# Gate projection tiles moved in between the products of a bidirectional SSD scan

## The chip, the core and the metric

The kernel runs on one core of a Trainium2 chip. The metric is device time in microseconds (us) of one execution. Three runs of the kernel before took 1272.42 to 1273.92 us, with a median of 1272.43.

## The reference, cut to what matters

The model has two layers on a latent stream of 256 tokens and a context of 256 tokens, width 1024. The first layer mixes tokens by latent attention, the second by a bidirectional Mamba-2 scan (SSD); a SwiGLU network follows each. The change is in the second mixer. There the input projection gives a gate z (2048 features), the scan's inputs and the step sizes; z is used only behind the scan, as SiLU(z) times the scan's output y:

```
z, xbc, dt_raw = split(concat([hc, hx]) @ w_in)
xs, bm, cm = split(silu(dw_conv(xbc)))
w      = cb * decay * dt                  # per head, 128 x 128 inside a chunk
y_diag = w @ xs                           # 'diagonal'
states = bm' @ (to_end * xs)              # 'states'
y_off  = cm @ h_start * exp(cum)          # 'carried'
y      = y_diag + y_off (forward and backward) + d_skip * xs
out    = rms_norm(y * silu(z)) @ w_o
```

The latent tokens are two chunks of 128; 32 heads form four groups of eight. So the scan has eight pairs m of a group g and a chunk c, m = 2g + c.

## The kernel before, in words

Five instruction queues are written out by hand, one for each engine (TensorE `pe`, VectorE `dve`, ScalarE `act`, GpSimd `pool`, SyncE `sp` for the DMAs). Each runs strictly in the order of the code, and semaphores tie them together.

**Weights.** Every projection works on tiles of 128 output features: a block of weights of 128 x 1024 comes by DMA into one of four buffers `raw` (`load`, line 303). ScalarE rounds it to `w_hi` (`hi`, line 266), VectorE takes the rest as `w_lo = raw - w_hi` (`lo`, line 998), and TensorE makes three products of each of eight slices, 24 matmuls of 256 columns for a gate tile (`three` and `tile`, lines 1567 and 1573). The four buffers are a ring: `hi(n)` waits until tile n - 4 is used (`w_used`), `lo(n)` waits for `hi(n)`, `load(n)` for `lo(n - 3)`.

**The gate stage.** After the convolutions TensorE runs the 16 gate tiles (`z_tile`, line 1975), alternating between PSUM banks 4 and 5. ScalarE takes each out with SiLU (line 921) and then makes `hi` of the block four tiles on. VectorE runs the twelve `lo` for gate tiles 4 to 15 and four more for the output projection in one loop (line 1514).

**The scan.** For each m, GpSimd multiplies masks by step sizes (`mask_forward`, `backward`), weighs x (`weigh_x`) and adds the skip term (`skip`); ScalarE makes the mask of the other direction (`mask_backward`), the exponentials (`exps`) and the first state (`start_state`); VectorE makes the weights W (`undecayed`, `decayed`), sums states (`states`), scales the carried part (`carried`), adds the diagonal part to y (`add_diagonal`, line 1499) and multiplies by the gate (`gate`, line 1506). TensorE's loop (line 2056) issues, in step m: `states(m+2)` (L2014), `decay(m+2, 0)` (L2002), `diagonal(m)` into bank 4 (L2033), `decay(m+2, 1)` (L2002), the four transposes `to_features(m)` into bank 5 (L2042), and `carried(m+2)` (L2024). `to_features(m)` waits for `add_diagonal(m)`. VectorE's loop (line 1523) issues `decayed(m+1)`, `states(m+2)`, `undecayed(m+2)`, `add_diagonal(m)`, `gate(m)`, `carried(m+2)`. Ahead of the loops stand steps for m = 0 and 1, the prelude. GpSimd's `mask_forward(0)` waits until all 16 gate tiles are used (line 236), since the mask's buffer lies over the tiles' operand.

Of the kernel before, what the change touches and what calls it, by code (L numbers as in the profile page):

```python
# [39 lines left out]
GH = 8  # L40
# [94 lines left out]

STATE_TILES = (((0, 0), (1, 2), (2, 4)), ((0, 1), (1, 3), (3, 5)))


# [5 lines left out]
def program(nc, a, out):  # L146
# [9 lines left out]
    with ExitStack() as fixed:  # L156
# [61 lines left out]
        with ExitStack() as ph:  # L218
            et = misc


            cbf, cbb = X[:, :, 0:128], X[:, :, 128:256]
            with ExitStack() as ph2:
                H1h, H1l = (sb(f"ssd_h_{p}", [128, KD, TOK], f32r, ph2) for p in ("hi", "lo"))
                up = sb("conv_in", [128, 2, 2, 260], f32, ph2)
                dtw = sb("dt_work", [128, 6, 256], f32, ph2)
                dtT = sb("dt_T", [64, TOK], f32, ph2)
                BT = sb("B_T", [128, GROUPS, LAT], f32, ph2)
            with ExitStack() as ph2:
                xs2 = sb("xs", [128, 3, GW], f32, ph2)  # L230
                def squared(g):

                    return xtok[:, 2:4, GW * g:GW * g + GW]


                xsf = (T[:, 0, :], T[:, 1, :], tab[:, TAB["cos"]:NTAB], xs2[:, 0, :], xs2[:, 1, :], xs2[:, 2, :])
                hst = sb("state", [128, 2, 2, GW], f32, ph2)
                mk = sb("dtA_mask", [128, 2, GH, 128], f32, ph2)
                E = sb("decay", [128, GH, 128], f32, ph2)
                Y = sb("y_tok", [128, 4, GW], f32, ph2)  # L240
                W = sb("W", [128, 2, GH, 128], f32, ph2)
            with ExitStack() as ph2:
                Hyh, Hyl = (sb(f"y_{p}", [128, KI, LAT], f32r, ph2) for p in ("hi", "lo"))
            sb("ssd_space", [128, 12304], f32, ph)
            xtok = sb("x_tok", [128, 4, INNER], f32, ph)
            Bt = sb("B_tok", [128, 4, GROUPS, 128], f32, ph)
            CT = sb("C_T", [128, GROUPS, LAT], f32, ph)
            zs = sb("z_gate", [128, KI, LAT], f32, ph)
            dt = sb("dt", [128, 4, 64], f32, ph)
            dtA = sb("dtA", [128, 4, 64], f32, ph)  # L250

            w6 = sb("state_w", [128, 6, SH], f32, ph)

        with ExitStack() as ph:
            H2h, H2l = (sb(f"ffn1_h_{p}", [128, KD, LAT], f32r, ph) for p in ("hi", "lo"))
# [35 lines left out]
        st_cp, st_dec, st_sum, off_mm = (sem(x) for x in ("st_copied", "st_dec", "st_sum", "off_mm"))  # L291
        mk_f, mk_b, dec_mm, dec_exp, gb, gd, wf = (sem(x) for x in (
            "masked_forward", "masked_backward", "dec_mm", "dec_exp", "g_backward", "g_done", "w_f32"))
        off_rd, y_off = sem("off_read"), sem("y_off_done")
        dg_mm, dx, yx, y_done, yt_mm, yt_done = (sem(x) for x in (
            "diag_mm", "dx", "y_dx", "y_done", "yt_mm", "yt_done"))
# [122 lines left out]
        def _(pool):  # L419
# [79 lines left out]
            def mask_forward(m):  # L499

                g, c = divmod(m, 2)
                if m >= 1:
                    pool.wait_ge(dec_mm, 2 * m - 1)
                nc.gpsimd.tensor_tensor(mk[:, 0, :, :], tabv("le").unsqueeze(1).to_broadcast([128, GH, 128]),
                                        per_head(dtA[:, 2 + c, GH * g:GH * g + GH], 128), MUL).then_inc(mk_f, 1)

            def backward(m):
# [9 lines left out]
            def skip(m):  # L517
# [10 lines left out]
                y = Y[:, 2 * (g % 2) + c, :]  # L528
                nc.gpsimd.tensor_tensor(y, y, T[:, 7, :], ADD).then_inc(yx, 1)

            pool.wait_ge(w6_done, 3)
            pool.wait_ge(conv_ev, 20)
            pool.wait_ge(dt_dve, 12)
            pool.wait_ge(cb_done, 4)
            backward(0)
            weigh_x(0)
            pool.wait_ge(w_used, SO)
            mask_forward(0)
            weigh_x(1)
            backward(1)  # L540
            mask_forward(1)
            weigh_x(2)
            backward(2)
            mask_forward(2)
# [19 lines left out]
        def _(act):  # L564
# [350 lines left out]
                    conv(8 + 4 * i + u, XS + 4 * i + u, XS + u, u % 2, "x")  # L915
            act.wait_ge(cum_mm, 1)
            A(et[:, :], bank[6][:, 0:384], ACT.Exp).then_inc(cum_exp, 1)
            with act.Fori(0, 4) as i:
                for u in range(4):
                    act.wait_ge(w_used, ZS + 4 * i + u + 1)  # L920
                    A(zs[:, ds(4 * i + u, 1), :].rearrange("p o t -> p (o t)"), bank[4 + u % 2][:, 0:LAT], ACT.Silu).then_inc(conv_y, 1)
                    hi(ZS + 4 * i + u + 4, ZS + u + 4)


            def mask_backward(m):

                g, c = divmod(m, 2)
                if m >= 1:
                    act.wait_ge(dec_mm, 2 * m)
                for h in range(GH):  # L930
                    at = 32 + GH * g + h
                    last = A(mk[:, 1, h, :], tabv("ge"), ACT.Copy, scale=dtA[:, 2 + c, at:at + 1])
                last.then_inc(mk_b, 1)

            def start_state(e):
# [14 lines left out]
            def square_gated(g):  # L950
# [2 lines left out]
                act.wait_ge(dg_mm, 2 * g + 2)  # L953
                A(squared(g), zs[:, 4 * g:4 * g + 4, :].rearrange("p (a f) t -> p a (f t)", a=2), ACT.Square).then_inc(gate_sq, 1)

            act.wait_ge(dt_dve, 12)
            mask_backward(0)
            start_state(0)
            exps(0)
            mask_backward(1)  # L960
# [3 lines left out]
            for m in range(8):  # L964
                if m < 6:
                    start_state(m + 2)
                    exps(m + 2)
                if m < 5:
                    mask_backward(m + 3)
                if m in (2, 4, 6):  # L970
                    square_gated(m // 2 - 1)
            sqrt_table(3)
# [22 lines left out]
        def _(dve):  # L995
# [496 lines left out]
            def decayed(m):  # L1492
                dve.wait_ge(gd, m + 1)
                dve.wait_ge(dec_exp, 2 * m + 2)
                if m >= 2:
                    dve.wait_ge(dg_mm, m - 1)
                V.tensor_tensor(W[:, m % 2, :, :], E[:, :, :], T[:, 2:4, :].rearrange("p a (h q) -> p (a h) q", q=128), MUL).then_inc(wf, 1)

            def add_diagonal(m):
                g, c = divmod(m, 2)  # L1500
# [5 lines left out]
            def gate(m):  # L1506

                g, c = divmod(m, 2)
                dve.wait_ge(yt_mm, m + 1)
                z = zs[:, 4 * g:4 * g + 4, 128 * c:128 * c + 128]  # L1510
                V.tensor_tensor(z, bank[5][:, :].rearrange("p (f q) -> p f q", q=128), z, MUL).then_inc(yt_done, 1)

            undecayed(0)
            with dve.Fori(0, 4) as i:
                for u in range(4):
                    lo(ZS + 4 * i + u + 4, ZS + u + 4)
            states(0)
            decayed(0)
            carried(0)
            states(1)  # L1520
            undecayed(1)
            carried(1)
            for m in range(8):
                if m < 7:
                    decayed(m + 1)
                if m < 6:
                    states(m + 2)
                    undecayed(m + 2)
                add_diagonal(m)
                gate(m)  # L1530
                if m < 6:
# [32 lines left out]
        def _(pe):  # L1564
# [407 lines left out]
                    last = mm(bank[CB_BANK[c]][:, 128 * g:128 * g + 128], BT[:, g, cs], CT[:, g, cs], start=True, stop=True)  # L1972
                last.then_inc(cb_mm, 1)

            def z_tile(t, u):
                tile(ZS + t, ZS + u, bank[4 + u % 2][:, 0:LAT], lambda k: H1h[:, k, CTX:TOK],
                     lambda k: H1l[:, k, CTX:TOK], 0, 8, True, True).then_inc(w_used, 1)

            z_tile(0, 0)
            to_tokens(22, 0, 18)  # L1980
            to_tokens(23, 1, 19)
            z_tile(1, 1)
            for u in range(2, 4):
                pe.wait_ge(conv_y, 23 + u)
                z_tile(u, u)
            with pe.Fori(1, 4) as i:
                for u in range(4):
                    pe.wait_ge(conv_y, 23 + 4 * i + u)
                    z_tile(4 * i + u, u)

            def decay(m, d_):

# [1 line left out]
                if d_ == 0 and m >= 1:  # L1999
                    pe.wait_ge(dec_exp, 2 * m)  # L2000
                for b in range(2):
                    last = mm(bank[6 + b][:, :], tabv(("gt", "lt")[d_]), mk[:, d_, 4 * b:4 * b + 4, :].rearrange("p h q -> p (h q)"),  # L2002
                              start=d_ == 0, stop=d_ == 1)
                last.then_inc(dec_mm, 1)

# [20 lines left out]
            def diagonal(m):  # L2026
                g, c = divmod(m, 2)
                pe.wait_ge(wf, m + 1)
                if m:
                    pe.wait_ge(y_done, m)  # L2030
                for h in range(GH):
                    xs = slice(64 * h, 64 * h + 64)
                    last = mm(bank[4][:, xs], W[:, m % 2, h, :], xtok[:, 2 + c, GW * g + 64 * h:GW * g + 64 * h + 64], start=True, stop=True)  # L2033
                last.then_inc(dg_mm, 1)

            def to_features(m):
                g, c = divmod(m, 2)
                pe.wait_ge(y_done, m + 1)
                if m:
                    pe.wait_ge(yt_done, m)  # L2040
                for f in range(4):
                    last = nc.tensor.transpose(bank[5][:, 128 * f:128 * f + 128], Y[:, 2 * (g % 2) + c, 128 * f:128 * f + 128], tabv("ident"))  # L2042
                last.then_inc(yt_mm, 1)

            pe.wait_ge(conv_ev, 20)
# [10 lines left out]
            for m in range(8):  # L2056
                if m < 6:
                    states(m + 2)
                    decay(m + 2, 0)
                diagonal(m)  # L2060
                if m < 6:
                    decay(m + 2, 1)
                to_features(m)
                if m < 6:
                    carried(m + 2)
# [124 lines left out]
```

## Time and profile before

| | before |
|---|---|
| median of three runs | 1272.43 us |
| the profiled execution's own time | 1271.95 us |
| its span, first to last instruction | 1270.2 us |
| TensorE busy | 1172.1 us (92%) |
| VectorE, ScalarE, GpSimd busy | 863.5, 589.7, 223.7 us |
| mean granted TensorE clock | 0.971 of full |

All times inside the execution count from the start of the span. PE is TensorE, DVE VectorE, ACT ScalarE, POOL GpSimd, SP the queue that issues the DMAs. The granted clock is 1.00 at 2.4 GHz and 0.50 at 1.2 GHz; a stretch with both has a mean in between. A wait is put down to the instruction that released it. The gate stage lies at 843.6 to 893.6 us, the scan at 893.6 to 998.3 us.

### The profile page before, as it was taken

Reading aid. Unit: us, or ns where it says so; the run is one execution under the profiler, and the core shown is the slowest. Engines: PE = TensorE matmul, PEld = TensorE weight load, DVE = VectorE, ACT = ScalarE, POOL = GpSimd, SP = SyncE. Lnnn points to the kernel's source line nnn. Section 1 sums busy time; section 2 is a strip of 40 time slices with the busy share of each in tenths; the row PEclk is TensorE's granted clock in tenths of the full one; section 3 lists DMA queues with packets and bytes.
Section 4 is the critical chain, followed back from the end, with each engine's and each line's share of the span. In section 5 each row is a group of like instructions: output and inputs, shape, how many; then the busy total and the mean of one; then the engine's idle time right before and its main releaser. Section 6 shows DMA issues by size and latency. Waiting matters only on the chain.

```text
span 1270.2 us, 19422 instructions
## 1 busy us (share of the span) xinstructions
PE 1172.1 (92%) x6954; PEld 977.9 (77%) x6954; DVE 863.5 (68%) x1311; ACT 589.7 (46%) x986; POOL 223.7 (18%) x174
## 2 busy tenths in 40 slices
PE   5799999898999999999998799999888798999997
PEld 3577776688888888878888778889444697999996
DVE  0896888886887777756665778775678655555454
ACT  3657888634422232222223664455532445655542
POOL 0202444422000000000112000010787422000010
PEclk9899999999999999989999999999989798999998
DMA  9443222230765555544442142326200053665562
GB/s 380 179 134 114 84 70 81 99 135 1 244 204 183 196 198 187 176 169 160 166 135 67 44 128 70 99 67 199 67 0 1 1 166 100 199 198 182 155 184 76
DMA packets 48173, 168.19 MB, mean 132 GB/s; under 512 B 5232, under 2 KB 6512, under 8 KB 47856
## 3 DMA queue, kind: packets, MB, share of 16 engines
q1 hardware_dynamic: 48112, 167.38, 39.7%
q8 instruction: 38, 0.62, 0.2%
q14 instruction: 23, 0.19, 0.0%
HBM read 166.31 MB, written 1.05 MB: 132 GB/s over the span
## 4 chain that ended last, share of the span: by engine, by line
PE 77%; DVE 12%; ACT 4%; issue 3%; DMA 1%; POOL 1%; SPq 1%; DVEq 0%; ACTq 0%; POOLq 0%
PE bank L1569 23%; PE bank L1570 23%; PE bank L1571 23%; DVE w_lo L1004 2%; DVE scratch L1488 1%; DMA raw<-in_w_in 1%; PE bank L2002 1%; PE bank L2014 1%; DVE softmax_max L1175 1%; ACT w_hi L575 1%; PE bank L2024 1%; DVE scratch L1373 1%; DVE mla_h_lo L1195 1%; PE bank L2033 1%; DVE vec_weights L1081 1%
## 5 line engine op out<-in xcount | busy, mean ns | idle before, releaser
L1004 DVE TENSOR_TENSOR w_lo<-raw,w_hi 128x1024 fp32r<-128x1024 f32 (+1 forms) x226 | 270.6, 1200 | 179.8 <-ACT w_hi L575 179.6
L575 ACT ACTIVATE w_hi<-raw 128x1024 fp32r<-128x1024 f32 (+1 forms) x226 | 230.9, 1023 | 271.8 <-PE bank L1571 249.6
L1569 PE MATMUL bank<-ffn_h_lo,w_hi 128*128 128x256 f32 (+1 forms) x736 | 246.2, 335 | 8.2 <-DVE ffn_h_lo L1041 4.9
L1570 PE MATMUL bank<-ffn_h_hi,w_hi 128*128 128x256 f32 (+1 forms) x736 | 245.3, 333 | 0.0
L1571 PE MATMUL bank<-ffn_h_hi,w_lo 128*128 128x256 f32 (+1 forms) x736 | 245.3, 333 | 0.0
L1569 PEld LDWEIGHTS bank<-ffn_h_lo,w_hi 128*128 128x128 f32 x736 | 140.5, 191 | 23.8 <-issue 5.2
L1570 PEld LDWEIGHTS bank<-ffn_h_hi,w_hi 128*128 128x128 f32 x736 | 140.6, 191 | 14.5
L1571 PEld LDWEIGHTS bank<-ffn_h_hi,w_lo 128*128 128x128 f32 x736 | 140.5, 191 | 14.4
L434 POOL TENSOR_TENSOR scratch<-scratch 128x512 f32<-128x512 f32 (+1 forms) x24 | 37.4, 1559 | 602.8 <-ACT scratch L584 602.8
L1569 PE MATMUL bank<-ffn_hidden_lo,w_hi 128*128 128x256 f32 (+1 forms) x374 | 124.3, 332 | 5.7 <-DVE ffn_hidden_lo L1333 5.7
L1569 PE MATMUL bank<-ssd_h_lo,w_hi 128*128 128x256 f32 (+2 forms) x360 | 120.7, 335 | 8.0 <-DVE w_lo L1004 4.8
L1570 PE MATMUL bank<-ffn_hidden_hi,w_hi 128*128 128x256 f32 (+1 forms) x374 | 123.7, 331 | 0.0
L1571 PE MATMUL bank<-ffn_hidden_hi,w_lo 128*128 128x256 f32 (+1 forms) x374 | 123.7, 331 | 0.0
L1570 PE MATMUL bank<-ssd_h_hi,w_hi 128*128 128x256 f32 (+2 forms) x360 | 117.9, 328 | 0.0
L1571 PE MATMUL bank<-ssd_h_hi,w_lo 128*128 128x256 f32 (+2 forms) x360 | 117.8, 327 | 0.0
L1373 DVE SCALAR_TENSOR_TENSOR scratch<-conv_in,par,scratch 128x512 f32<-128x512 f32 (+1 forms) x96 | 67.9, 707 | 28.5 <-ACT scratch L880 21.9
L1569 PEld LDWEIGHTS bank<-ffn_hidden_lo,w_hi 128*128 128x128 f32 x374 | 71.0, 190 | 13.7 <-DVE ffn_hidden_lo L1333 6.4
L1569 PEld LDWEIGHTS bank<-ssd_h_lo,w_hi 128*128 128x128 f32 (+1 forms) x360 | 68.8, 191 | 16.2 <-DVE w_lo L1004 5.2
L1570 PEld LDWEIGHTS bank<-ffn_hidden_hi,w_hi 128*128 128x128 f32 x374 | 71.1, 190 | 7.2
L1571 PEld LDWEIGHTS bank<-ffn_hidden_hi,w_lo 128*128 128x128 f32 x374 | 71.0, 190 | 7.2
L1081 DVE SCALAR_TENSOR_TENSOR matvec_products<-scratch,silu_c_rows 128x1024 f32<-128x1024 f32 x56 | 73.7, 1316 | 0.0
L1571 PEld LDWEIGHTS bank<-ssd_h_hi,w_lo 128*128 128x128 f32 (+1 forms) x360 | 68.6, 190 | 6.6
(266 smaller groups left out, 2152.8 us busy)
## 6 DMA issues: line engine op xcount, KB each, us to landing
raw<-in_w SPq DMA_DIRECT2D x120, 512.0 KB, 4.3
scratch<-in_vec_w SPq DMA_DIRECT2D x56, 512.0 KB, 3.5
vec_weights<-in_vec_w SPq DMA_DIRECT2D x24, 512.0 KB, 3.5
raw<-in_w_xbc SPq DMA_DIRECT2D x24, 512.0 KB, 3.4
ada_start<-in_ada_w SPq DMA_DIRECT2D x8, 1024.0 KB, 17.4
raw<-in_w_z SPq DMA_DIRECT2D x16, 512.0 KB, 3.5
raw<-in_w_so SPq DMA_DIRECT2D x16, 512.0 KB, 4.3
raw<-in_w SPq DMA_DIRECT2D x16, 384.0 KB, 3.8
```

What stands on the lines that cost most here:

```text
L434: nc.gpsimd.tensor_tensor(T[:, ACC[w], 0:n], before, T[:, (b + k) % 2, 0:n], ADD).then_inc(sq_used, 2 if k == 1 else 1)
L575: A(wh[s % RING][:, 0:c], raw[s % RING][:, 0:c], ACT.Copy).then_inc(w_hi, 1)
L1004: V.tensor_tensor(wl[s % RING][:, 0:c], raw[s % RING][:, 0:c], wh[s % RING][:, 0:c].bitcast(f32), SUB).then_inc(w_lo, 1)
L1081: V.scalar_tensor_tensor(dst, buf, 1.0, crow[:, s, :], MUL, MUL, accum_out=m).then_inc(done, 1)
L1175: V.tensor_reduce(mx[:, c], bank[p][:, :], AX.X, ALU.max).then_inc(maxed, 1)
L1195: V.tensor_tensor(halves(Ol, i // 2, i % 2, r), bank[3][64 * r:64 * r + 64, 0:256].rearrange("p (s t) -> p s t", s=2), halves(Oh, i // 2, ...
L1373: V.scalar_tensor_tensor(acc, up[:, u, seg, r:r + 256], par[:, ds(PAR["conv_w"] + 5 * t + r, 1)], acc, MUL, ADD).then_inc(conv_tap, 1)
L1488: last = V.scalar_tensor_tensor(T[:, 2 + h // 4, q], cbf[:, 4 * c + g, :], dt[:, 2 + c, GH * g + h:GH * g + h + 1], T[:, 4 + h // 4, q], M ...
L1569: mm(o, lh, rl, start=first, stop=False)
L1570: mm(o, lh, rh, start=False, stop=False)
L1571: return mm(o, ll, rh, start=False, stop=final)
L2002: last = mm(bank[6 + b][:, :], tabv(("gt", "lt")[d_]), mk[:, d_, 4 * b:4 * b + 4, :].rearrange("p h q -> p (h q)"), start=d_ == 0, stop=d_ ...
```

## The change

Only four gate tiles are left ahead of the scan. In each step m = 0 to 5, TensorE runs tile 4 + 2m behind the first `decay` and tile 5 + 2m behind the second. ScalarE's evictions (now a plain copy) with their `hi`, and VectorE's `lo`, are placed in their loops to match. SiLU runs once for each group, over four tiles. The transposes go into bank 4, which `diagonal` also uses, and bank 5 is kept for the moved tiles. The masks and W now lie in the context half of the tiles' operand (`h_space`), which the gate tiles don't read, and `mask_forward(0)` waits only for the convolution's tiles. Cut to its core:

```diff
+def z_bank(t):
+    return 4 + t % 2 if t < 4 else 5
@@ buffers
+                hf = sb("h_space", [128, 2 * KD, TOK], f32, ph2)
-                mk = sb("dtA_mask", [128, 2, GH, 128], f32, ph2)
-                E = sb("decay", [128, GH, 128], f32, ph2)
-                Y = sb("y_tok", [128, 4, GW], f32, ph2)
-                W = sb("W", [128, 2, GH, 128], f32, ph2)
+            E = sb("decay", [128, GH, 128], f32, ph)
+            Y = sb("y_tok", [128, 4, GW], f32, ph)
+            def mask_at(d_):
+                return hf[:, 0:KD, 128 * d_:128 * d_ + 128]
+            def weights_at(u):
+                return hf[:, KD:2 * KD, 128 * u:128 * u + 128]
@@ GpSimd
+            pool.wait_ge(w_used, ZS)
+            pool.wait_ge(dt_dve, 12)
+            mask_forward(0)
             pool.wait_ge(w6_done, 3)
             pool.wait_ge(conv_ev, 20)
-            pool.wait_ge(dt_dve, 12)
+            weigh_x(0)
             pool.wait_ge(cb_done, 4)
             backward(0)
-            weigh_x(0)
-            pool.wait_ge(w_used, SO)
-            mask_forward(0)
             weigh_x(1)
+            mask_forward(1)
             backward(1)
-            mask_forward(1)
@@ ScalarE
-            with act.Fori(0, 4) as i:
-                for u in range(4):
-                    act.wait_ge(w_used, ZS + 4 * i + u + 1)
-                    A(zs[:, ds(4 * i + u, 1), :].rearrange("p o t -> p (o t)"), bank[4 + u % 2][:, 0:LAT], ACT.Silu).then_inc(conv_y, 1)
-                    hi(ZS + 4 * i + u + 4, ZS + u + 4)
+            def z_out(t):
+                act.wait_ge(w_used, ZS + t + 1)
+                A(zs[:, t, :], bank[z_bank(t)][:, 0:LAT], ACT.Copy).then_inc(z_cp, 1)
+                hi(ZS + t + 4, ZS + t + 4)
+            def z_silu(g):
+                act.wait_ge(z_cp, 4 * g + 4)
+                z = zs[:, 4 * g:4 * g + 4, :]
+                A(z, z, ACT.Silu).then_inc(z_done, 1)
@@
+            z_out(0)
+            z_out(1)
             act.wait_ge(dt_dve, 12)
             mask_backward(0)
+            z_out(2)
+            z_out(3)
+            z_silu(0)
             start_state(0)
             exps(0)
@@
             for m in range(8):
                 if m < 6:
                     start_state(m + 2)
+                    z_out(4 + 2 * m)
                     exps(m + 2)
+                    z_out(5 + 2 * m)
                 if m < 5:
                     mask_backward(m + 3)
+                if m in (1, 3, 5):
+                    z_silu((m + 1) // 2)
@@ VectorE
                 dve.wait_ge(yt_mm, m + 1)
+                dve.wait_ge(z_done, g + 1)
                 z = zs[:, 4 * g:4 * g + 4, 128 * c:128 * c + 128]
-                V.tensor_tensor(z, bank[5][:, :].rearrange("p (f q) -> p f q", q=128), z, MUL).then_inc(yt_done, 1)
+                V.tensor_tensor(z, bank[4][:, :].rearrange("p (f q) -> p f q", q=128), z, MUL).then_inc(yt_done, 1)
@@
+            lo(ZS + 4, ZS + 4)
+            lo(ZS + 5, ZS + 5)
             undecayed(0)
-            with dve.Fori(0, 4) as i:
-                for u in range(4):
-                    lo(ZS + 4 * i + u + 4, ZS + u + 4)
             states(0)
             decayed(0)
             carried(0)
+            lo(ZS + 6, ZS + 6)
+            lo(ZS + 7, ZS + 7)
             states(1)
@@
                 if m < 6:
+                    lo(ZS + 8 + 2 * m, ZS + 8 + 2 * m)
                     states(m + 2)
                     undecayed(m + 2)
+                    lo(ZS + 9 + 2 * m, ZS + 9 + 2 * m)
                 add_diagonal(m)
                 gate(m)
@@ TensorE
-            def z_tile(t, u):
-                tile(ZS + t, ZS + u, bank[4 + u % 2][:, 0:LAT], lambda k: H1h[:, k, CTX:TOK],
+            def z_tile(t):
+                if t >= 2:
+                    pe.wait_ge(z_cp, t - 1 if t < 4 else t)
+                tile(ZS + t, ZS + t, bank[z_bank(t)][:, 0:LAT], lambda k: H1h[:, k, CTX:TOK],
                      lambda k: H1l[:, k, CTX:TOK], 0, 8, True, True).then_inc(w_used, 1)
@@ diagonal(m)
                 pe.wait_ge(wf, m + 1)
                 if m:
-                    pe.wait_ge(y_done, m)
+                    pe.wait_ge(yt_done, m)
+                else:
+                    pe.wait_ge(z_cp, 3)
@@ to_features(m)
                 pe.wait_ge(y_done, m + 1)
-                if m:
-                    pe.wait_ge(yt_done, m)
@@
                 if m < 6:
                     states(m + 2)
                     decay(m + 2, 0)
+                    z_tile(4 + 2 * m)
                 diagonal(m)
                 if m < 6:
                     decay(m + 2, 1)
+                    z_tile(5 + 2 * m)
                 to_features(m)
                 if m < 6:
                     carried(m + 2)
```

## Rows read from the trace of the kernel before

**Rows 1.** Busy time by engine, the scan's stretch; its columns are in the second line

```profile
core 0: us, PE busy (x) PEld busy (x) DVE busy (x) ACT busy (x) POOL busy (x), PEclk, DMA share, GB/s
...
893.60:998.30 104.70, 88.45 (x305) 48.82 (x305) 77.20 (x120) 39.13 (x96) 83.49 (x54) 0.91 0.04 12
```

**Rows 2.** Waits of TensorE from 893 to 1008: us in total, times, longest

```profile
PE bank L2042 <- DVE y_tok L1504: 13.9, 6, 3.4
```

**Rows 3.** Timeline, TensorE, one step: start, us, operation, count, idle time before

```profile
948.16 0.66 PE L2042 MATMUL bank<-tab,y_tok 128*128 128x128 f32 x4 [1.97 <-DVE y_tok L1504]
948.65 1.88 PE L2024 MATMUL bank<-state,C_T 128*128 128x512 f32 x4
950.37 2.74 PE L2014 MATMUL bank<-xs,B_tok 128*128 128x512 f32 x6
952.95 1.88 PE L2002 MATMUL bank<-dtA_mask,tab 128*128 128x512 f32 x4
954.66 1.89 PE L2033 MATMUL bank<-x_tok,W 128*128 128x64 f32 x16
956.39 1.94 PE L2002 MATMUL bank<-dtA_mask,tab 128*128 128x512 f32 x4
```

**Rows 4.** Timeline: a gate tile's last matmul, eviction, split; and an `add_diagonal`

```profile
868.11 0.39 ACT L921 ACTIVATE z_gate<-bank 128x256 f32 x1 [0.84 <-PE bank L1571]
...
870.52 0.28 PE L1571 MATMUL bank<-ssd_h_hi,w_lo 128*128 128x256 f32 x1
...
870.94 0.38 ACT L921 ACTIVATE z_gate<-bank 128x256 f32 x1 [1.50 <-PE bank L1571]
...
872.30 1.23 DVE L1004 TENSOR_TENSOR w_lo<-raw,w_hi 128x1024 fp32r<-128x1024 f32 x1 [1.60 <-ACT w_hi L575]
...
947.43 0.68 DVE L1504 TENSOR_TENSOR y_tok<-y_tok,bank 128x512 f32<-128x512 f32 x1
```

**Rows 5.** Timeline, TensorE, from the gate stage to the end of step 5

```profile
859.18 0.39 PE L1569 MATMUL bank<-ssd_h_lo,w_hi 128*128 128x256 f32 x1 [3.01 <-DVE w_lo L1004]
...
895.65 1.96 PE L2002 MATMUL bank<-dtA_mask,tab 128*128 128x512 f32 x4 [2.13 <-POOL dtA_mask L504]
...
914.23 1.98 PE L2002 MATMUL bank<-dtA_mask,tab 128*128 128x512 f32 x4 [0.32 <-POOL dtA_mask L504]
...
927.44 3.58 PE L2014 MATMUL bank<-xs,B_tok 128*128 128x512 f32 x6
...
986.57 1.89 PE L2033 MATMUL bank<-x_tok,W 128*128 128x64 f32 x16
```

**Rows 6.** Timeline, VectorE and GpSimd

```profile
906.40 0.68 DVE L1454 TENSOR_TENSOR scratch<-bank,silu_c_and_mod_rows 128x512 f32<-128x512 f32 x1
...
907.72 2.18 DVE L1488 SCALAR_TENSOR_TENSOR scratch<-residual,dt,scratch 128x128 f32<-128x128 f32 x8
...
909.98 1.90 POOL L512 TENSOR_TENSOR scratch<-residual,dt 128x1024 f32<-128x1024 f32 x1 [2.80 <-DVE scratch L1488]
...
895.02 1.56 DVE L1004 TENSOR_TENSOR w_lo<-raw,w_hi 128x1024 fp32r<-128x1024 f32 x1 [1.60 <-ACT w_hi L575]
```

**Rows 7.** Timeline, the scan's tail: `diagonal(7)` on TensorE and `gate(6)` on VectorE

```profile
992.82 3.52 PE L2033 MATMUL bank<-x_tok,W 128*128 128x64 f32 x16
...
993.06 0.69 DVE L1511 TENSOR_TENSOR z_gate<-bank,z_gate 128x512 f32<-128x512 f32 x1 [1.21 <-PE bank L2042]
```

**Rows 8.** Granted clock (PEclk) of three stretches behind pauses, and one of the pauses

```profile
859.10:866.00 6.90, 6.82 (x57) 6.82 (x58) 4.37 (x5) 3.00 (x4) 0.00 (x0) 1.00 0.72 246
...
923.00:929.80 6.80, 6.68 (x12) 3.32 (x13) 3.56 (x5) 0.17 (x1) 6.80 (x6) 0.55 0.00 0
972.70:979.50 6.80, 6.79 (x15) 3.18 (x16) 4.18 (x5) 2.29 (x5) 6.64 (x5) 0.75 0.00 0
...
923.12 1.12 PE L2042 MATMUL bank<-tab,y_tok 128*128 128x128 f32 x4 [3.40 <-DVE y_tok L1504]
```

**Rows 9.** A table load on ScalarE (timeline), and the gate's weight loads (page)

```profile
862.40 1.28 ACT L921 ACT_TABLE_LOAD   x1 [4.77 <-PE bank L1571]
...
raw<-in_w_z SPq DMA_DIRECT2D x16, 512.0 KB, 3.5
```

More of the change, by code:

```diff
@@ L229, in program @@
             with ExitStack() as ph2:
+                hf = sb("h_space", [128, 2 * KD, TOK], f32, ph2)
                 xs2 = sb("xs", [128, 3, GW], f32, ph2)
-                def squared(g):
-                    return xtok[:, 2:4, GW * g:GW * g + GW]
-                xsf = (T[:, 0, :], T[:, 1, :], tab[:, TAB["cos"]:NTAB], xs2[:, 0, :], xs2[:, 1, :], xs2[:, 2, :])
                 hst = sb("state", [128, 2, 2, GW], f32, ph2)
-                mk = sb("dtA_mask", [128, 2, GH, 128], f32, ph2)
-                E = sb("decay", [128, GH, 128], f32, ph2)
-                Y = sb("y_tok", [128, 4, GW], f32, ph2)
-                W = sb("W", [128, 2, GH, 128], f32, ph2)
             with ExitStack() as ph2:
@@ L252, in program, with squared @@
             w6 = sb("state_w", [128, 6, SH], f32, ph)
+            E = sb("decay", [128, GH, 128], f32, ph)
+            Y = sb("y_tok", [128, 4, GW], f32, ph)
+            def squared(g):
+                return xtok[:, 2:4, GW * g:GW * g + GW]
+            xsf = (T[:, 0, :], T[:, 1, :], tab[:, TAB["cos"]:NTAB], xs2[:, 0, :], xs2[:, 1, :], xs2[:, 2, :])
+            def mask_at(d_):
+                return hf[:, 0:KD, 128 * d_:128 * d_ + 128]
+            def weights_at(u):
+                return hf[:, KD:2 * KD, 128 * u:128 * u + 128]
         with ExitStack() as ph:
@@ L293, in program @@
             "masked_forward", "masked_backward", "dec_mm", "dec_exp", "g_backward", "g_done", "w_f32"))
+        z_cp, z_done = sem("z_copied"), sem("z_done")
         off_rd, y_off = sem("off_read"), sem("y_off_done")
@@ L503, in mask_forward @@
                     pool.wait_ge(dec_mm, 2 * m - 1)
-                nc.gpsimd.tensor_tensor(mk[:, 0, :, :], tabv("le").unsqueeze(1).to_broadcast([128, GH, 128]),
+                nc.gpsimd.tensor_tensor(mask_at(0), tabv("le").unsqueeze(1).to_broadcast([128, GH, 128]),
                                         per_head(dtA[:, 2 + c, GH * g:GH * g + GH], 128), MUL).then_inc(mk_f, 1)
@@ L931, in mask_backward @@
                     at = 32 + GH * g + h
-                    last = A(mk[:, 1, h, :], tabv("ge"), ACT.Copy, scale=dtA[:, 2 + c, at:at + 1])
+                    last = A(mask_at(1)[:, h, :], tabv("ge"), ACT.Copy, scale=dtA[:, 2 + c, at:at + 1])
                 last.then_inc(mk_b, 1)
@@ L1496, in decayed @@
                     dve.wait_ge(dg_mm, m - 1)
-                V.tensor_tensor(W[:, m % 2, :, :], E[:, :, :], T[:, 2:4, :].rearrange("p a (h q) -> p (a h) q", q=128), MUL).then_inc(wf, 1)
+                V.tensor_tensor(weights_at(m % 2), E[:, :, :], T[:, 2:4, :].rearrange("p a (h q) -> p (a h) q", q=128), MUL).then_inc(wf, 1)
             def add_diagonal(m):
@@ L1973, in _ @@
                 last.then_inc(cb_mm, 1)
-            def z_tile(t, u):
-                tile(ZS + t, ZS + u, bank[4 + u % 2][:, 0:LAT], lambda k: H1h[:, k, CTX:TOK],
+            def z_tile(t):
+                if t >= 2:
+                    pe.wait_ge(z_cp, t - 1 if t < 4 else t)
+                tile(ZS + t, ZS + t, bank[z_bank(t)][:, 0:LAT], lambda k: H1h[:, k, CTX:TOK],
                      lambda k: H1l[:, k, CTX:TOK], 0, 8, True, True).then_inc(w_used, 1)
-            z_tile(0, 0)
+            z_tile(0)
             to_tokens(22, 0, 18)
             to_tokens(23, 1, 19)
[L1982 to L1989, printed above, removed]
+            for t in range(1, 4):
+                z_tile(t)
             def decay(m, d_):
@@ L2001, in decay @@
                 for b in range(2):
-                    last = mm(bank[6 + b][:, :], tabv(("gt", "lt")[d_]), mk[:, d_, 4 * b:4 * b + 4, :].rearrange("p h q -> p (h q)"),
+                    last = mm(bank[6 + b][:, :], tabv(("gt", "lt")[d_]), mask_at(d_)[:, 4 * b:4 * b + 4, :],
                               start=d_ == 0, stop=d_ == 1)
@@ L2029, in diagonal @@
                 if m:
-                    pe.wait_ge(y_done, m)
+                    pe.wait_ge(yt_done, m)
+                else:
+                    pe.wait_ge(z_cp, 3)
                 for h in range(GH):
                     xs = slice(64 * h, 64 * h + 64)
-                    last = mm(bank[4][:, xs], W[:, m % 2, h, :], xtok[:, 2 + c, GW * g + 64 * h:GW * g + 64 * h + 64], start=True, stop=True)
+                    last = mm(bank[4][:, xs], weights_at(m % 2)[:, h, :], xtok[:, 2 + c, GW * g + 64 * h:GW * g + 64 * h + 64], start=True, stop=True)
                 last.then_inc(dg_mm, 1)
@@ L2038, in to_features @@
                 pe.wait_ge(y_done, m + 1)
-                if m:
-                    pe.wait_ge(yt_done, m)
                 for f in range(4):
-                    last = nc.tensor.transpose(bank[5][:, 128 * f:128 * f + 128], Y[:, 2 * (g % 2) + c, 128 * f:128 * f + 128], tabv("ident"))
+                    last = nc.tensor.transpose(bank[4][:, 128 * f:128 * f + 128], Y[:, 2 * (g % 2) + c, 128 * f:128 * f + 128], tabv("ident"))
                 last.then_inc(yt_mm, 1)
```

## The prediction

> **What bounds the kernel now.** I read the busy table and the slices of the page first: TensorE is busy in 92% of the span, so what can be won is TensorE time that is lost. The stretch with the scan over the eight (group, chunk) pairs m is where it loses some: TensorE is busy 88.45 of 104.70 us there and its granted clock is 0.91 of full [rows 1]. The table of waits names the loss: TensorE waits 13.9 us in six places for `add_diagonal` before the transposes of `to_features` [rows 2]. This is what the change may fill: 12 of the 16 gate tiles, each a block of pure TensorE work, move from the stretch ahead of the scan into six of its steps.
>
> The timeline of one step [rows 3] prices the scan's products at full clock, from start to start: transposes 0.49, `carried` 1.72, `states` 2.58, one `decay` 1.71, `diagonal` 1.73 us. A gate tile takes 2.83 us, from one eviction to the next [rows 4].
>
> **Where the scan starts.** TensorE comes free of gate tile 3 at 859.18 - 3.01 = 856.17 and now waits for tile 4; the scan's first product starts at 895.65 [rows 5]. After the change the scan starts at 856.17, 39.48 us earlier, if its inputs are there. They are: `mask_forward(0)`, which today waits for the last gate tile and holds TensorE 2.13 us, moves ahead of it beside the convolutions; `mask_backward(0)` and the first weighing of x lie under tiles 1 to 3. VectorE's `undecayed(0)` comes behind two splits `lo`, but it waits for GpSimd anyway.
>
> The prelude is paced by VectorE: `undecayed(1)` frees GpSimd's buffer, then `backward(2)` and `mask_forward(2)` run, then `decay(2,0)` starts, today at 914.23 [rows 5]. VectorE gets `lo(ZS+6)` and `lo(ZS+7)` ahead of that, 2 x 1.23 us [rows 4]. So `decay(2,0)` starts at 914.23 - 39.48 + 2.46 = 877.21: **a lead of 37.02 us**.
>
> **The new step, and the wait in it.** TensorE's queue in step m is now states, decay, gate tile 4+2m, diagonal, decay, gate tile 5+2m, transposes, carried. The work up to the second tile's end is 2.58 + 1.71 + 2.83 + 1.73 + 1.71 + 2.83 = 13.39 us. Then come the transposes, which need `add_diagonal(m)` from VectorE. But VectorE has `lo(ZS+9+2m)` ahead of `add_diagonal(m)`, and that split needs the `hi` of ScalarE, which overwrites the ring buffer that tile 5+2m has just read and so waits for its last matmul. The ring has four buffers, and this `hi` is exactly four tiles on. So the end of the second tile starts a chain that TensorE has to sit out. Its length stands in the rows of the gate stage: from the start of a tile's last matmul, 870.52, over the eviction and `hi` to the start of `lo`, 872.30, is 1.78; `lo` is 1.23 [rows 4]; `add_diagonal` is 0.68 [rows 4], and the transposes start 0.05 behind it [rows 3, 4]. TensorE would have gone on 0.12 after that last matmul (a 24th of 2.83). **The wait is 1.78 + 1.23 + 0.68 + 0.05 - 0.12 = 3.62 us in each of six steps**, where today's six come to 13.9 together.
>
> Does VectorE reach that `lo` in time? The first split of the step can start at 7.12 - 0.12 + 1.78 = 8.78 from the step's start and ends at 10.01; `states` on VectorE takes 907.72 - 906.40 = 1.32; `undecayed` takes 2.18 with GpSimd idle [rows 6], as it will be (it is busy 83.49 us in eight steps [rows 1], so 10.4 of a step of 20): 13.51, ahead of 15.05, when `lo(ZS+9+2m)` is ready. It does. GpSimd, released by `undecayed`, then runs two masks of 1.90 us [rows 6], from about 13.6 to 17.4, beside that `lo`. The one split that the trace shows beside a GpSimd operation took 1.56 [rows 6], 0.33 over the usual; the bounds are 0 and a split that waits for the second mask's end, 17.4 - 15.05 = 2.3. I take 0.33, the same operation: the wait becomes 3.95. The Trainium skill, SBUF — State Buffer, "Who interferes with whom", says that a VectorE instruction with two SBUF inputs and a GpSimd instruction that reads SBUF lock each other out for a whole instruction; by that the split would stand still up to 2.3 us and the sum below would be some 12 us higher. The row at 895.02 shows less, but there the split had started first.
>
> The step is 13.39 + 3.95 + 0.49 + 1.72 = **19.55 us**.
>
> **The sum at full clock.** Step 0, from `decay(2,0)` on: 19.55 - 2.58 = 16.97, today 927.44 - 914.23 = 13.21 [rows 5]; the lead falls by 3.76 to 33.26. Steps 1 to 5 take 986.57 - 927.44 = 59.13 today [rows 5], 11.83 each; 5 x (19.55 - 11.83) = 38.60. That is 5.34 us behind. In the tail, `diagonal(7)` now shares its bank with the transposes of chunk 6 and waits for `gate(6)`: 993.06 + 0.69 - 992.82 = 0.93 [rows 7]; in the earlier steps `carried` and more lie between, so it costs nothing there. Together **+6.3 us**.
>
> **The clock.** After 3.40 us of waiting before the transposes at 923.12, TensorE's granted clock is 0.55 over the next 6.8 us, nearly all of it at the lower level, 1.2 GHz; after a shorter pause before 972.70 it is 0.75; after the 3.01 us before 859.18 it stays 1.00 [rows 5, 8]. The loss is (1 - 0.55) x 6.8 = 3.06, (1 - 0.75) x 6.8 = 1.70 and 0 us. The transposes, `carried` and `states` that run then are on the path. A wait of 3.95 is longer than the 3.40, so the zero gets little weight: I take 2.1 a step, a little under the mean 2.38 of the two that fell, with 0 and 3.06 as ends. Six steps: **+12.6 us**. (The pause ahead of `decay(2,0)` could lower it once more, 1.70 at most; that is left to the range.)
>
> The rest at nothing: SiLU of a group is one instruction of 1024 columns, at most four times the 0.39 of 256 [rows 4], and each turn to it and back loads two tables of 1.28 [rows 9]; ScalarE is busy 39.13 of 104.70 us [rows 1], and SiLU stands behind `mask_backward`, where nothing is due until the next step's `start_state`. The Exp table comes back ahead of the wait for `decay`. If that cover were gone, 1.28 in three steps. Masks and weights now lie with a stride; `gate` reads z in runs of 128 and takes 0.69 [rows 7], as `add_diagonal` does without runs, so 0. The weight loads of SP are triggered by the splits, 3.5 us to landing [rows 9], two steps ahead of use: 0.
>
> The profiled execution took 1271.95 us, 0.48 under the median of the runs shown. 1271.95 + 6.3 + 12.6 = 1290.9: **1291 us**.
>
> **Rivals.**
> The clock stays up: the pause before 859.18 speaks for it, those before 923.12 and 972.70 against. +6.3 only, 1278 us. Chance 0.10.
> GpSimd locks the split out until its second mask ends [rows 6]: six times 2.3 - 0.33 = 2.0, +12 more, 1303 us. (This is the rule of the Trainium skill, SBUF — State Buffer, told above.) For it speaks that the two masks follow each other without a gap, against it the 1.56. Chance 0.10.
> TensorE is the bound and the wait does not appear, because the split is not what `add_diagonal` waits for last: the gate tiles then fill today's 13.9 us. Six waits of 3.95 fall away: 6.3 - 23.7 = -17.4, 1254.5 us. It decides where wait and lost clock together come under 17.4 / 6 = 2.9 us a step. Today's wait of 1.97 before 948.16 [rows 3] shows that `add_diagonal` can be that close; against it stands the order of VectorE's queue. Chance 0.06.
> The forecast has 0.72; 0.02 is for a failure to move the tiles as written.
>
> **How the numbers follow.** 1291 is the likeliest case; its own range, from clock losses of 1.2 to 3.06 a step, is 1285 to 1297. The range reaches down to the case with the full clock and up to nearly the locked-out split: 1278 to 1302. 0.2% (2.5 us, what a measurement of this kernel tells from no change) either way: faster 0.06, which is the third rival; same 0.04, from the lower edge of the first; slower 0.90.
>
> **What the profile would show.** The scan's first `decay` near 856 and `decay(2,0)` near 877; in the table of waits six waits of the transposes on `add_diagonal` of 3.4 us or more each, with `lo` just ahead of it on VectorE and nothing else due; a step of 19 to 22 us between transposes; the clock under 0.8 behind each. Wrong would be transposes that follow the second tile within a microsecond, or a step under 18 us.

## The result, and the profile after

The changed kernel takes 1289.24 us (median of four runs, 1288.76 to 1289.32), the kernel before 1272.99 beside it. The ratio is 1.0126, 95% interval 1.0109 to 1.0144: slower by 1.3%, 16 us. The profiled execution took 1288.76 us. Two lines of the page:

```profile
span 1287.0 us, 19341 instructions
...
PE 1177.3 (91%) x6954; PEld 980.7 (76%) x6954; DVE 861.2 (67%) x1311; ACT 596.3 (46%) x992; POOL 228.4 (18%) x174
```

TensorE executes the same 6954 matmuls. It is busy 5.2 us longer than before, and its idle time grew by 11.6 us (from 98.1 to 109.7). The table of TensorE's waits between 840 and 1030 us, of the changed kernel (who waits for whom; us in total, times, longest), answers to [rows 2]; L2066 are the transposes of `to_features`, L1532 is `add_diagonal`:

```profile
PE bank L2066 <- DVE y_tok L1532: 25.0, 8, 3.8
...
PE bank L2026 <- POOL h_space L517: 2.7, 1, 2.7
...
PE bank L1956 <- DVE x_tok L1408: 0.9, 1, 0.9
PE bank L2059 <- DVE z_gate L1540: 0.9, 1, 0.9
```

13.9 us of waiting have become 25.0. Of these, 4.3 before and 4.2 now lie in the tail, behind the last moved tile; in the six steps 9.6 us have become 20.7. The end of step 1 in the timeline of the changed kernel (start, us, engine, line) shows what it is made of:

```profile
911.92 0.28 PE L1603 MATMUL bank<-ssd_h_hi,w_lo 128*128 128x256 f32 x1
911.99 1.90 POOL L525 TENSOR_TENSOR scratch<-residual,dt 128x1024 f32<-128x1024 f32 x1 [9.88 <-DVE scratch L1516]
912.24 0.38 ACT L935 ACTIVATE z_gate<-bank 128x256 f32<-128x256 f32 x1 [1.75 <-PE bank L1603]
912.52 1.05 ACT L588 ACTIVATE w_hi<-raw 128x1024 fp32r<-128x1024 f32 x1
...
913.60 1.36 DVE L1032 TENSOR_TENSOR w_lo<-raw,w_hi 128x1024 fp32r<-128x1024 f32 x1 [1.69 <-ACT w_hi L588]
913.85 2.88 POOL L517 TENSOR_TENSOR h_space<-tab,dtA 128x1024 f32<-128x1024 f32 x1
914.89 0.68 DVE L1532 TENSOR_TENSOR y_tok<-y_tok,bank 128x512 f32<-128x512 f32 x1
...
915.62 0.66 PE L2066 MATMUL bank<-tab,y_tok 128*128 128x128 f32 x4 [3.42 <-DVE y_tok L1532]
```

The second tile's last matmul starts at 911.92; its eviction, the `hi` four tiles on, the split, `add_diagonal` and the transposes follow one another, and TensorE stands still for 3.42 us. In front of the split VectorE has waited 1.69 us, so it was in time and had nothing else to do that it was allowed to do.

The fixed points on TensorE in the changed kernel, first `decay`, `decay(2,0)`, start of step 1, `diagonal(6)` and `diagonal(7)`, answer to [rows 5, 7]:

```profile
858.01 1.88 PE L2026 MATMUL bank<-h_space,tab 128*128 128x512 f32 x4
...
879.72 1.98 PE L2026 MATMUL bank<-h_space,tab 128*128 128x512 f32 x4 [2.68 <-POOL h_space L517]
...
897.79 3.52 PE L2038 MATMUL bank<-xs,B_tok 128*128 128x512 f32 x6
...
1002.50 1.90 PE L2059 MATMUL bank<-x_tok,h_space 128*128 128x64 f32 x16
...
1009.29 1.08 PE L2059 MATMUL bank<-x_tok,h_space 128*128 128x64 f32 x4 [0.88 <-DVE z_gate L1540]
```

The scan starts 895.65 - 858.01 = 37.6 us earlier than before. Steps 1 to 5 take 1002.50 - 897.79 = 104.7 us, 20.94 each, where they took 11.83: five times 9.1 us give back the lead and more. Behind the waits the clock is down, here in steps 0, 1 and 3 (stretches of 6.8 us; columns as in [rows 1], the third number from the end is the granted clock):

```profile
894.60:901.40 6.80, 6.73 (x15) 3.18 (x16) 3.22 (x5) 0.60 (x1) 6.72 (x6) 0.75 0.27 77
915.60:922.40 6.80, 6.78 (x15) 3.18 (x16) 5.08 (x6) 3.24 (x5) 6.11 (x6) 0.75 0.26 78
...
957.50:964.30 6.80, 6.78 (x15) 3.44 (x16) 4.41 (x6) 3.24 (x5) 6.01 (x6) 0.76 0.25 80
```

### The profile page after: what moved, and what is told of

It is laid out like the page before. It is cut to its first block, busy times and chain, and to the rows that moved or that the text cites. A ratio compares the mean times of both kernels' runs of the same rounds, so it can differ in the third digit from the quotient of the medians.

```text
span 1287.0 us, 19341 instructions
## 1 busy us (share of the span) xinstructions
PE 1177.3 (91%) x6954; PEld 980.7 (76%) x6954; DVE 861.2 (67%) x1311; ACT 596.3 (46%) x992; POOL 228.4 (18%) x174
## 4 chain that ended last, share of the span: by engine, by line
PE 71%; DVE 14%; ACT 7%; issue 4%; DMA 1%; POOL 1%; SPq 1%; DVEq 0%; ACTq 0%; POOLq 0%
PE bank L1601 21%; PE bank L1602 20%; PE bank L1603 20%; DVE scratch L1401 5%; DVE w_lo L1032 2%; PE bank L2026 2%; ACT w_hi L588 2%; DMA raw<-in_w_in 1%; PE bank L2038 1%; ACT scratch L893 1%; PE bank L2048 1%; PE bank L2059 1%; DVE softmax_max L1203 1%; ACT conv_in L890 1%; DVE mla_h_lo L1223 1%
## 5 line engine op out<-in xcount | busy, mean ns | idle before, releaser
L1032 DVE TENSOR_TENSOR w_lo<-raw,w_hi 128x1024 fp32r<-128x1024 f32 (+1 forms) x226 | 275.6, 1222 | 206.0 <-ACT w_hi L588 205.8
L1601 PE MATMUL bank<-ssd_h_lo,w_hi 128*128 128x256 f32 (+2 forms) x360 | 125.6, 349 | 5.3 <-DVE ssd_h_lo L1306 2.6
L1602 PEld LDWEIGHTS bank<-ssd_h_hi,w_hi 128*128 128x128 f32 (+1 forms) x360 | 68.9, 191 | 8.8 <-issue 2.9
```

What stands on the lines that cost most here:

```text
L1032: V.tensor_tensor(wl[s % RING][:, 0:c], raw[s % RING][:, 0:c], wh[s % RING][:, 0:c].bitcast(f32), SUB).then_inc(w_lo, 1)
L1601: mm(o, lh, rl, start=first, stop=False)
L1602: mm(o, lh, rh, start=False, stop=False)
```

## The experiments

Two theories stood against the forecast's: that VectorE's own load makes `add_diagonal` late, and that two more tiles are simply more work than a step has room for. Each run has its kernel before on the same chip; ratios are to that.

**One line of VectorE's queue.** The split that waits for the second tile goes behind `gate`:

```diff
                     undecayed(m + 2)
-                    lo(ZS + 9 + 2 * m, ZS + 9 + 2 * m)
                 add_diagonal(m)
                 gate(m)
                 if m < 6:
+                    lo(ZS + 9 + 2 * m, ZS + 9 + 2 * m)
```

> One line of VectorE's queue moves: lo(ZS+9+2m) from ahead of add_diagonal(m) to behind gate(m). Theory A (the order of VectorE's queue makes the wait: second gate tile, hi, lo, add_diagonal, transposes): the transposes wait under 1.5 us instead of 3.4 and the clock stays at 1.00 in steps 0 to 5; a step falls from 20.9 to 16.4 us, six of them give back 27 us: 1262 us, faster than the kernel before. Rival B (VectorE's own load, undecayed above all, is what add_diagonal waits for): the wait stays at 3 us or more and the time within 3 us of 1289. Rival C (two more tiles a step are simply more TensorE work than the scan has room for): a step of 19 us or more, 1280 us or more.

Measured: 1262.28 us, ratio 0.9925 (0.9908 to 0.9941). TensorE's waits, and the transposes of steps 1 and 2:

```profile
PE bank L2066 <- DVE y_tok L1532: 8.6, 8, 4.3
```

```profile
907.27 0.66 PE L2066 MATMUL bank<-tab,y_tok 128*128 128x128 f32 x4 [0.37 <-DVE y_tok L1532]
...
923.93 0.65 PE L2066 MATMUL bank<-tab,y_tok 128*128 128x128 f32 x4 [0.82 <-DVE y_tok L1532]
```

Theory A holds: 1262 us was expected. The same work in every engine, one line later, and the waits in the six steps fall under 1 us; steps 1 to 5 take 16.39 us each. The slower kernel turns into one that beats the kernel before. Rivals B and C are out: VectorE has the time, and the scan has the room.

**The other split too.** In addition `lo(ZS+8+2m)` goes from ahead of `states(m+2)` to behind `undecayed(m+2)`:

```diff
-                    lo(ZS + 8 + 2 * m, ZS + 8 + 2 * m)
                     states(m + 2)
                     undecayed(m + 2)
+                    lo(ZS + 8 + 2 * m, ZS + 8 + 2 * m)
```

> As the run before it, and lo(ZS+8+2m) moves from ahead of states(m+2) to behind undecayed(m+2) as well. Theory A: undecayed no longer waits for the first gate tile, the last 0.7 us of wait before the transposes goes, a step takes the 15.6 us of TensorE work: 1258 us, some 4 us under the run before. Rival B: undecayed now runs beside GpSimd's weighing of x and slows to 4.5 us, and nothing is won over the run before, or up to 3 us lost.

Measured: 1259.51 us, ratio 0.9897 (0.9881 to 0.9914). The same transposes, with no wait left in them:

```profile
907.57 0.60 PE L2066 MATMUL bank<-tab,y_tok 128*128 128x128 f32 x4
...
923.19 0.60 PE L2066 MATMUL bank<-tab,y_tok 128*128 128x128 f32 x4
```

From 891 to 970 us TensorE is busy without a gap, at a clock of 1.00 (columns as in [rows 1]):

```profile
891.00:970.00 79.00, 79.00 (x440) 57.48 (x439) 56.70 (x89) 42.07 (x83) 55.18 (x33) 1.00 0.24 74
```

A step is 15.6 us, the sum of its TensorE work, as the third rival of the prediction had it; it came true with the other order of the queue. `undecayed` did run slower beside GpSimd in two of the six steps (48 operations in 17.0 us instead of 13.1), and it cost nothing, since TensorE has no wait left there. The run is 2.8 us under the one before, not the 4 expected: the scan is shorter by 4.75 us (first `decay` to `diagonal(6)`, 112.98 instead of 117.73), but in this execution it started 1.8 us later, at 859.25 instead of 857.48, though nothing ahead of it differs between the two.

**The wait kept, and filled.** Six matmuls that compute nothing of use keep TensorE busy:

```diff
                     z_tile(5 + 2 * m)
+                    pe.wait_ge(z_cp, 6 + 2 * m)
+                    for _ in range(6):
+                        mm(bank[5][:, 256:512], ones[:, :], tab[:, 128:384], start=True, stop=True)
                 to_features(m)
```

> TensorE gets six matmuls of 256 columns with no use (ones times a constant table, into the unused half of bank 5) behind the second gate tile of each step, 0.43 us each, to fill the wait; the output is as before. Theory A (the wait pulls the clock down and that costs about 9.5 us of the 16 in six steps, on top of the wait itself): the granted clock stays at 1.00 behind the transposes, transposes, carried and states take 4.8 us instead of 6.2 to 6.5, and the time falls to 1280 us, while the transposes start as late behind the second tile as now. Rival B (the pace behind the wait is set by others, the clock costs nothing): 1289 us. Rival C (the matmuls themselves come in the way): above 1290 us.

Measured: 1280.55 us, ratio 1.0064 (1.0047 to 1.0081), where the changed kernel has 1.0126. Two stretches behind the transposes of steps 1 and 3:

```profile
914.60:921.40 6.80, 6.72 (x20) 3.37 (x21) 5.68 (x7) 3.30 (x5) 6.72 (x6) 1.00 0.25 78
953.20:960.00 6.80, 6.78 (x21) 3.44 (x22) 5.72 (x6) 3.23 (x4) 6.72 (x6) 1.00 0.25 77
```

The clock stays at its upper level, and a step falls from 20.94 to 19.24 us, by 1.7. The transposes come as late as they did: from the second `decay` to them it is 914.68 - 906.49 = 8.19 us here and 915.62 - 907.43 = 8.19 in the changed kernel. So the two parts are told apart: the wait is the queue's, and some 8 us (1.0126 against 1.0064 of the time before) come on top from the clock that falls in it.

**The first mask.** `mask_forward(0)` goes from beside the last convolutions to behind `backward(0)`:

```diff
             pool.wait_ge(dt_dve, 12)
-            mask_forward(0)
...
             backward(0)
+            mask_forward(0)
             weigh_x(1)
```

> mask_forward(0) of GpSimd goes from beside the last convolutions to behind backward(0). Theory A (beside the convolutions it holds up two taps of VectorE for 1.5 us and so TensorE for 0.9): the two taps take 1.65 us instead of 3.12, the 0.9 us that TensorE waits for x_tok before the last transposes of the convolutions goes, the scan's first decay starts 0.9 us earlier, about 1288.3 us. Rival B (the late start is spread from earlier stages): no difference in the start of the scan, or a later one because weigh_x(1) comes 1.9 us later.

Measured: 1290.39 us, ratio 1.0139 (1.0122 to 1.0156): nothing won. In the changed kernel the mask holds up VectorE's last two taps of a convolution and with them TensorE:

```profile
837.92 1.90 POOL L517 TENSOR_TENSOR h_space<-tab,dtA 128x1024 f32<-128x1024 f32 x1 [133.94 <-PE bank L1603]
838.14 3.12 DVE L1401 SCALAR_TENSOR_TENSOR scratch<-conv_in,par,scratch 128x512 f32<-128x512 f32 x2 [0.15 <-DVE scratch L1401]
...
849.02 0.63 PE L1956 MATMUL bank<-tab,scratch 128*128 128x128 f32 x4 [0.94 <-DVE x_tok L1408]
```

In this run the taps take 1.65 us and that wait is gone, but the scan's first product waits for the mask instead, twice as long:

```profile
838.48 1.65 DVE L1401 SCALAR_TENSOR_TENSOR scratch<-conv_in,par,scratch 128x512 f32<-128x512 f32 x2 [0.15 <-DVE scratch L1401]
...
859.28 1.96 PE L2026 MATMUL bank<-h_space,tab 128*128 128x512 f32 x4 [1.90 <-POOL h_space L517]
```

So the mask's early place does cost 0.94 us, and this is not the place that saves it.

**The splits in the prelude.** On top of both repairs above, `lo(ZS+6)` and `lo(ZS+7)` move:

```diff
-            lo(ZS + 6, ZS + 6)
-            lo(ZS + 7, ZS + 7)
             states(1)
             undecayed(1)
             carried(1)
+            lo(ZS + 6, ZS + 6)
+            lo(ZS + 7, ZS + 7)
```

> As e1b, and in the prelude lo(ZS+6) and lo(ZS+7) go from ahead of states(1) to behind carried(1) on VectorE. Theory A (the prediction's step that these two splits hold decay(2,0) back, by 2.46 us): the wait of decay(2,0) for mask_forward(2), 2.67 us, goes nearly whole and the time falls by 2 to 2.7 us under e1b, to 1257 us. Rival B (GpSimd is late by itself there): the wait stays over 2 us and the time within 0.7 us of e1b's 1259.5.

Measured: 1255.40 us, ratio 0.9883 (0.9860 to 0.9905). `decay(2,0)` waits 0.22 us instead of 2.68, and some 1.3 us of it come back as a wait in step 0, whose VectorE work starts later:

```profile
875.53 1.99 PE L2026 MATMUL bank<-h_space,tab 128*128 128x512 f32 x4 [0.22 <-POOL h_space L517]
...
888.00 0.66 PE L2066 MATMUL bank<-tab,y_tok 128*128 128x128 f32 x4 [1.32 <-DVE y_tok L1532]
```

Theory A is right about the wait, and not about the time: from the first `decay` to `diagonal(6)` it takes 111.8 us instead of the 113.0 with both splits moved, so 1.2 us are won in the scan. The ratios of the two runs (0.9883 and 0.9897) are not told apart.

**Two more repairs.** On top of that, `mask_forward(0)` stands just ahead of `weigh_x(0)`, and the last two sets of transposes use bank 5 (the waits of `diagonal` and of the transposes follow it):

```diff
-                V.tensor_tensor(z, bank[4][:, :].rearrange("p (f q) -> p f q", q=128), z, MUL).then_inc(yt_done, 1)
+                V.tensor_tensor(z, bank[5 if m >= 6 else 4][:, :].rearrange("p (f q) -> p f q", q=128), z, MUL).then_inc(yt_done, 1)
```

> As e7, with two repairs more: mask_forward(0) behind the last convolution, just ahead of weigh_x(0), and the transposes of chunks 6 and 7 back in bank 5, which no gate tile needs by then, so that diagonal(7) waits for add_diagonal(6) alone. Theory A: no split or tap is held up by the first mask (0.94 us), the 0.88 us that diagonal(7) waits for gate(6) goes; 1.8 us under e7, 1255 us. Rival B (the tail and the start are paced by others, as mask_forward(0) behind backward(0) showed): within 0.7 us of e7.

Measured: 1256.88 us, ratio 0.9887 (0.9864 to 0.9910): not told apart from the run before. The wait of `diagonal(7)` for the gate is gone, and a new one stands in the prelude, where the later mask pushes back `undecayed(0)` and the first state:

```profile
865.50 0.70 PE L2048 MATMUL bank<-state,C_T 128*128 128x512 f32 x1 [2.45 <-DVE state L1486]
...
977.41 3.52 PE L2061 MATMUL bank<-x_tok,h_space 128*128 128x64 f32 x16
```

**SiLU in each eviction again**, beside the changed kernel:

```diff
-                A(zs[:, t, :], bank[z_bank(t)][:, 0:LAT], ACT.Copy).then_inc(z_cp, 1)
+                A(zs[:, t, :], bank[z_bank(t)][:, 0:LAT], ACT.Silu).then_inc(z_cp, 1)
```

> Beside the changed kernel: SiLU back in the eviction of every gate tile, no SiLU over a group; SiLU and Exp then alternate in each step and load tables of 1.28 us, twice or more a step. Theory A (the loads fall into ScalarE's idle time ahead of its waits, so SiLU by the group is worth nothing in this order): 1287 to 1291 us. Rival B (a load stands between the second tile's end and its hi): 1.28 us on the wait of each step, 7.7 us more, 1297 us.

Measured: 1286.90 us, ratio 1.0132 (1.0110 to 1.0154), against 1.0126 of the changed kernel. ScalarE in step 1:

```profile
902.68 1.28 ACT L967 ACT_TABLE_LOAD   x1
904.84 1.09 ACT L967 ACTIVATE decay<-bank 128x512 f32<-128x512 f32 x2 [0.87 <-PE bank L2023]
905.94 1.28 ACT L935 ACT_TABLE_LOAD   x1
907.67 0.38 ACT L935 ACTIVATE z_gate<-bank 128x256 f32<-128x256 f32 x1 [0.45 <-PE bank L1600]
```

Both loads end while ScalarE would have waited for TensorE anyway (0.87 and 0.45 us are left). So SiLU by the group is worth nothing measurable here.

## Why the prediction was right, point by point

**The wait of the new step** was the forecast's core, and it was right in place and cause, and a little too long. Forecast: 3.95 us from where TensorE would go on, which is 3.79 in the profile's count (a matmul's recorded 0.28 less the 0.12 to the next). Measured: 3.78, four times 3.42, 3.28. The run with one line moved shows the cause. The 0.33 taken for GpSimd was the part too large: the split, alone 1.23, took 1.73 us in step 0, 1.36 or 1.37 in steps 1 to 4, and 1.22 in step 5, where GpSimd has nothing to do, and the wait follows it. From the last matmul to the split it was 1.68 in step 1, not 1.78.

The prediction took all 13.9 us of the old waits for something that the tiles may fill. Two of the six waits lie behind the last moved tile, where none can fill them; its sum did not use the 13.9. In the kernel before:

```profile
991.91 1.12 PE L2042 MATMUL bank<-tab,y_tok 128*128 128x128 f32 x4 [3.45 <-DVE y_tok L1504]
...
997.18 1.12 PE L2042 MATMUL bank<-tab,y_tok 128*128 128x128 f32 x4 [0.85 <-DVE y_tok L1504]
```

**GpSimd's lock** (second rival) held the split of the changed kernel only for the rest of one operation, not until the second one's end. The prediction reads the row at 895.02 as a split that had started ahead of GpSimd. It was the other way round, as GpSimd's own line in the kernel before shows:

```profile
893.60 1.90 POOL L504 TENSOR_TENSOR dtA_mask<-tab,dtA 128x1024 f32<-128x1024 f32 x1 [37.07 <-PE bank L1571]
```

This mask ran until 895.50. The split came at 895.02, took 0.33 us more than alone, and went ahead of what GpSimd had next. So it is in the changed kernel: the split stands in line at 913.60, before GpSimd's first operation ends at 913.89, and it is the second, the mask, that has to wait (2.88 us instead of 1.90). In the run with one line moved, the mask starts 0.02 us ahead of the split, and the split takes 2.96 us:

```profile
925.22 1.90 POOL L517 TENSOR_TENSOR h_space<-tab,dtA 128x1024 f32<-128x1024 f32 x1
```

```profile
925.24 2.96 DVE L1032 TENSOR_TENSOR w_lo<-raw,w_hi 128x1024 fp32r<-128x1024 f32 x1
```

That is what the Trainium skill says in SBUF — State Buffer, "Who interferes with whom": the one that starts first keeps the other out for its whole length. The run agrees with it to 0.15 us: held out so, the split would take 1.90 - 0.02 + 1.23 = 3.11. The rival's mistake was the turn, not the rule: it let the second GpSimd operation in ahead of a split that already stood in line.

**The clock** fell in all six steps, as forecast, but for less: transposes, `carried` and `states` took 6.48, 6.49, 6.48, 6.38 and 6.19 us instead of 4.79, and in step 5 the first two 3.60 instead of 2.21. That is 9.5 us, not 12.6: every step lost 1.4 to 1.7 us, at or under the smaller of the two rows (1.70), none near 3.06. Why one pause of 3.40 us in the kernel before cost 3.06 and the new ones of 3.42 cost 1.7 is not shown. The filled wait gave back 1.7 us a step.

**The lead** at `decay(2,0)` was 914.23 - 879.72 = 34.5 us, not 37.0. Three things are in the difference. 0.87 us were there before the first moved instruction: the last but one transposes of the convolutions start at 837.67, before at 836.80 (in three executions with the same code ahead of it, it comes at 837.14, 838.44 and 838.92, so it moves by itself). 0.94 is the first mask, which the forecast had moved "beside the convolutions" at no cost; there it costs two taps their turn. The other 0.67 lie between the first `decay` and `decay(2,0)`. The two splits in the prelude took 3.84 us, not 2.46, beside GpSimd's weighing of x. With them moved the stretch takes 18.95 us instead of 21.71, so they cost 2.76 of TensorE's time, 0.30 over the forecast; 0.37 stay without them, 0.27 of it a wait of `carried` for the first state.

**The tail** was 0.88 us for the shared bank, forecast 0.93. **SiLU by the group** at nothing was right: no wait in the scan is put down to it, and undoing it changes nothing measurable. The sum came to +16.8 us in the span where 18.9 were forecast: 3.1 too much for the clock and 2.0 for the wait, 2.5 too little for the start, the rest small. So the mechanism was right, and that the number came within 2 us is in part luck: errors of some 5 and 2.5 us stood against each other.

The third rival, TensorE without a wait, was priced at 1254.5 us. It needed the other place for the splits, and with all of them moved the kernel takes 1255.4, 15.9 us under its kernel before, where the rival had 17.4. That the two times agree so well is luck: the lead was shorter than the rival took it, and the kernel before ran at 1271.3 beside it.

## What to carry to other kernels

Work that is moved in between other work brings its helpers along: for each helper, ask what it waits for and who stands behind it in the same queue. A weight split that waits for the tile just finished must not stand ahead of what the next product needs; one line decided between 1.3% slower and 0.75% faster. Price a wait together with the clock that it costs: here 3.4 us of standing still cost another 1.4 to 1.7.

## What the runs showed of the hardware that was not expected

The split on VectorE and an operation of GpSimd do not run side by side here: the split takes 2.96 us instead of 1.23 behind a mask that started just ahead of it, and the mask 2.88 instead of 1.90 where the split already stood in line. `add_diagonal`, which reads one of its inputs from a PSUM bank, was not slowed: 0.68 us beside the running mask at 914.89, as in the kernel before. An edit that seems to touch only the order can so move about 1 to 2 us from one engine to the other.
